# Decoder layer with routed experts on one core: the weight regions of two slots exchanged, and the pair loop split into untested and tested pairs

## The edit

The regions of w2 in the two slots change their former tenants: `x2` moves to region 1 and `mixT` to region 4. The first w2 (slot 0) is loaded in four parts, each after the two row tiles of `x2` that lie in its place have been stored and read by the norm; three parts go in between the tile stores, one after them. The second half of the last expert's w1 waits for the index list instead of for the first gather, and its w2 no longer waits for `x2`. On PE, DVE, ACT and POOL the loop over 80 pairs, each tested against `n_iters`, becomes 64 pairs without a test (there are at least 64 in any routing) and four groups of four, with a test for the group and one for each pair; the body stands twice in the program. Several semaphores of the sort before the loop become two (`sort_ready`, `sort_done`), in the same order, and are left out below.

```diff
...
         bias_b = early[:, D:D + NCAT]
         cos_s = early[:, D + NCAT:D + NCAT + NT * HD].rearrange("p (t d) -> p t d", t=NT)
         sin_s = early[:, D + NCAT + NT * HD:].rearrange("p (t d) -> p t d", t=NT)
-        reg_p, reg_w, reg_kv, reg_h = region(big, 0), region(big, 1), region(big, 3), region(big, 4)
+        reg_p, reg_w, reg_kv, reg_h = region(big, 0), region(big, 4), region(big, 3), region(big, 1)
         reg_qa, reg_qb = region(big, 2)[:, 0:4096], region(big, 2)[:, 4096:8192]
         reg_ka, reg_g = region(big, 5)[:, 0:2048], region(big, 5)[:, 2048:4096]
         hT = reg_h.rearrange("p (k n) -> p k n", k=KD)
...
 NPAD = 168
 NBLOCKS = S * TOPK // QB + NEXP
 PAIRS = NBLOCKS // 2
+SURE = S * TOPK // QB // 2
 ROWS = S + QB
 DG = D // NG
 FG = FF // NG
...
             return ctx.enter_context(nc.semaphore(name))
 
         bank = [ctx.enter_context(nc.psum_tensor(f"xbank{i}", [P, 512], F32)) for i in range(8)]
-        x2 = region(big, 4).rearrange("p (t n) -> p t n", t=NT)
-        mixT = region(big, 1).rearrange("p (k n) -> p k n", k=KD)
+        x2 = region(big, 1).rearrange("p (t n) -> p t n", t=NT)
+        mixT = region(big, 4).rearrange("p (k n) -> p k n", k=KD)
         wo_s = region(big, 3).rearrange("p (k n) -> p k n", k=KD)
         slots = big[:, :].rearrange("p (s r k n) -> p s r k n", s=2, r=3, k=4)
         w1k = [[slots[:, b, 0 if k < 4 else 2, k % 4, :] for k in range(KD)] for b in range(2)]
...
-        xn_out, acc_out = [sem("xn_out0"), sem("xn_out1")], sem("acc_out")
+        xn_out, acc_out = [sem("xn_out0"), sem("xn_out1")], [sem(f"acc_out{q}") for q in range(W2P)]
...
         gather_go, scatter_go = sem("gather_go"), sem("scatter_go")
         f_g, f_in, f_rms, f_ready, f_out = sem("f_g"), [sem(f"f_in{t}") for t in range(NT)], sem("f_rms"), sem("f_ready"), sem("f_out")
 
-        fin = [x2[:, t, :] for t in range(NT)]
+        fin = [region(big, 4)[:, t * D:(t + 1) * D] for t in range(NT)]
         fin_g, fin_junk = stage[:, 4 * D:5 * D], stage[:, 5 * D:6 * D]
 
         w1_d = a["w1"][0].rearrange("e (k p) n -> e k p n", p=P)
...
         N_ROUTE = (KD + 2) * 16
 
         raw_d = tab_d.rearrange("(r q) v -> r (q v)", q=QB)
+
+        def pairs(eng, n_iters, body):
+
+            with eng.Fori(0, SURE) as i:
+                body(i)
+            with eng.Fori(0, (PAIRS - SURE) // 4) as o:
+                with eng.If(o * 4 + SURE < n_iters):
+                    with eng.Fori(0, 4) as k:
+                        with eng.If(o * 4 + k + SURE < n_iters):
+                            body(o * 4 + k + SURE)
 
         def block_iters(eng):
 
...
             sp.wait_ge(setup, 2)
             sp.dma_start(xn_d[S:ROWS, :], junk[0:QB, :]).then_inc(zero_out, 16)
             sp.dma_start(acc_d[S:ROWS, :], junk[0:QB, :]).then_inc(zero_out, 16)
+            def first_w2(q):
+
+                sp.wait_ge(acc_out[q], 32)
+                sp.wait_ge(rms2_ready, 2 * q + 2)
+                sp.dma_start(w2q[0][q], w2_d[0, q]).then_inc(w2_in[q], 16)
             for t in range(NT):
                 sp.wait_ge(x2_done, 2 * (t + 1))
-                sp.dma_start(acc_d[t * P:(t + 1) * P, :], x2[:, t, :]).then_inc(acc_out, 16)
+                sp.dma_start(acc_d[t * P:(t + 1) * P, :], x2[:, t, :]).then_inc(acc_out[t // 2], 16)
                 sp.wait_ge(xn_ready, t + 1)
                 sp.dma_start(xn_d[t * P:(t + 1) * P, :], xn[t % 2]).then_inc(xn_out[t % 2], 16)
                 if t == 3:
...
                         first_w1(q)
                     sp.wait_ge(bias_out, 16 * (NG + 1))
                     load_bias(0, bias[0])
+                if t >= 3 and t % 2:
+                    first_w2(t // 2 - 1)
 
             sp.wait_ge(o_proj, 2 * NT)
-            for q in range(W2P):
-                sp.dma_start(w2q[0][q], w2_d[0, q]).then_inc(w2_in[q], 16)
 
             def load_last(k):
                 sp.wait_ge(w1_in[k], 16)
                 sp.dma_start(w1k[1][k], w1_d[NEXP - 1, k]).then_inc(w1_in[k], 16)
-            for k in range(4):
+            load_last(0)
+            first_w2(W2P - 1)
+            for k in range(1, 4):
                 load_last(k)
 
-            sp.wait_ge(xg_in[0], 16)
             for n in range(2):
                 sp.wait_ge(xn_out[n], 16 * NT // 2)
             sp.wait_ge(list_ready, 1)
+            sp.wait_ge(idx_ready, 1)
             for k in range(4, KD):
                 load_last(k)
             sp.wait_ge(bias_in, 16 * NG)
             load_bias(NEXP - 1, bias[1])
-
-            sp.wait_ge(acc_out, 16 * NT)
-            sp.wait_ge(rms2_ready, NT)
-            sp.wait_ge(xn_ready, NT)
             for q in range(W2P):
                 sp.wait_ge(w2_in[q], 16)
                 sp.dma_start(w2q[1][q], w2_d[NEXP - 1, q]).then_inc(w2_in[q], 16)
...
             for n in range(2):
                 pool.dma_start(spare[:, 8 + n:9 + n], eps_c[0:1, :]).then_inc(rows_added, 16)
             pool.wait_ge(zero_out, 32)
-            pool.wait_ge(acc_out, 16 * NT)
+            for q in range(W2P):
+                pool.wait_ge(acc_out[q], 32)
             for n in range(2):
                 pool.wait_ge(xn_out[n], 16 * NT // 2)
             pool.wait_ge(tab_out, 16 * NT * TOPK)
...
             gather(1, 1, False)
             gather(2, 0, True)
             gather(3, 1, True)
-            with pool.Fori(0, PAIRS) as i:
-                with pool.If(i < n_iters):
-                    gather(i * 2 + 4, 0, True)
-                    scatter(i * 2, 0)
-                    gather(i * 2 + 5, 1, True)
-                    scatter(i * 2 + 1, 1)
+            def pair(i):
+                gather(i * 2 + 4, 0, True)
+                scatter(i * 2, 0)
+                gather(i * 2 + 5, 1, True)
+                scatter(i * 2 + 1, 1)
+            pairs(pool, n_iters, pair)
             scatter(n_iters * 2, 0)
             for n in range(2):
                 pool.wait_ge(xg_in[n], n_iters * 16 + 32)
...
             n_iters = block_iters(act)
             act.wait_ge(idx_ready, 1)
             sigmoid(0)
-            with act.Fori(0, PAIRS) as i:
-                with act.If(i < n_iters):
-                    for m in range(2):
-                        sigmoid(i * 2 + (m + 1))
-                        weigh_y(i * 2 + m, m)
+            def pair(i):
+                for m in range(2):
+                    sigmoid(i * 2 + (m + 1))
+                    weigh_y(i * 2 + m, m)
+            pairs(act, n_iters, pair)
             weigh_y(n_iters * 2, 0)
             for t in range(NT):
                 act.wait_ge(f_in[t], 16)
...
             n_iters = block_iters(dve)
             swiglu(0, 0)
             turn_x(2, 0, 1)
-            with dve.Fori(0, PAIRS) as i:
-                with dve.If(i < n_iters):
-                    for m in range(2):
-                        n = i * 2 + (m + 1)
-                        add_b2(i * 2 + m, m)
-                        swiglu(n, 1 - m)
-                        turn_x(n + 2, 1 - m, i + (m + 1))
+            def pair(i):
+                for m in range(2):
+                    n = i * 2 + (m + 1)
+                    add_b2(i * 2 + m, m)
+                    swiglu(n, 1 - m)
+                    turn_x(n + 2, 1 - m, i + (m + 1))
+            pairs(dve, n_iters, pair)
             add_b2(n_iters * 2, 0)
             dve.wait_ge(f_g, 16)
             for t in range(NT):
...
             pe.wait_ge(list_ready, 1)
             pe.wait_ge(xT_ready, 1)
             up(0, 0, 16, range(0, 8))
-            with pe.Fori(0, PAIRS) as i:
-                with pe.If(i < n_iters):
-                    for m in range(2):
-                        n, b = i * 2 + (m + 1), 1 - m
-                        now = weights_of(n)
-                        pe.wait_ge(xT_ready, n + 1)
-                        pe.wait_ge(up_taken, n)
-                        up(n, b, now, range(0, 7))
-                        before = weights_of(i * 2 + m)
-                        down(i * 2 + m, m, before)
-                        up(n, b, now, range(7, 8))
+            def pair(i):
+                for m in range(2):
+                    n, b = i * 2 + (m + 1), 1 - m
+                    now = weights_of(n)
+                    pe.wait_ge(xT_ready, n + 1)
+                    pe.wait_ge(up_taken, n)
+                    up(n, b, now, range(0, 7))
+                    before = weights_of(i * 2 + m)
+                    down(i * 2 + m, m, before)
+                    up(n, b, now, range(7, 8))
+            pairs(pe, n_iters, pair)
             down(n_iters * 2, 0, weights_of(n_iters * 2))
 
 _INS = ["x", "attn_norm_g", "w_in", "b_in", "swa_sinks", "diff_lambda_q1", "diff_lambda_k1", "diff_lambda_q2", "diff_lambda_k2",
```

(19 more changed lines are left out.)

## The program it belongs to

```
x = x + mixed @ w_o
logits = rms_norm(x) @ router_w + router_b
top_vals, top_idx = top_k(logits, 4);  gates = softmax(top_vals)
# the (row, expert) pairs are sorted by expert and padded to blocks
for each block of rows of one expert e:
    h = xblk @ w1[e] + b1[e];  g, u = split(h)
    g = min(g, 7);  u = clip(u, -7, 7)
    y = (g * sigmoid(1.702 * g) * (u + 1)) @ w2[e] + b2[e]
    x[row] += gate * y
out = rms_norm(x) * final_norm_g
```

## Where the time went without the edit

| what | value |
|---|---|
| median of 3 runs | 2749.7 us (2749.29 to 2752.17) |
| the profiled execution | 2756.03 us, its span 2753.8 us |
| granted TensorE clock, mean | 0.944 |
| PE, DVE, ACT, POOL busy | 91%, 32%, 13%, 18% of the span |
| idle of PE in the up product, waiting for weights | 140.0 us, 78 times |
| first four w1 loads of the second half of slot 0 issued | 893.51 us |
| row numbers of the lists (`row_i`) written by VectorE | 978.07 us, for 0.16 us |
| `idx_all` and `gate_all` complete | 995.33 us, and 0.19 us more |
| first up product starts | 999.91 us |

### One profiled run, no edit

One profiled execution on the slowest core, in us unless ns is written; L12 is line 12 of the kernel. 1 busy time (PEld: TensorE's weight loads), 2 busy tenths in 40 slices (PEclk: granted clock), 3 DMA queues, 4 the chain that ended last, 5 costly groups with the idle time before them and its releaser, 6 DMA issues.

```text
span 2753.8 us, 56739 instructions
## 1 busy us (share of the span) xinstructions
PE 2501.9 (91%) x21774; PEld 1067.0 (39%) x21775; DVE 871.2 (32%) x2217; ACT 361.8 (13%) x919; POOL 509.2 (18%) x643
## 2 busy tenths in 40 slices
PE   8999899999999949879997997997997999989974
PEld 4644455644444513323332342332332333323421
DVE  4431456611012422222332332332332333323323
ACT  2000455410002300000000000000000000000002
POOL 0000000000001222212231222232231332322321
PEclk9999899999999969989998998998998999999987
DMA  4110000230014485999889969669529358374564
GB/s 145 61 46 0 8 9 1 64 113 23 15 67 144 139 300 192 392 398 361 335 326 390 359 222 393 213 215 385 194 55 375 88 197 308 94 274 144 173 246 145
DMA packets 148210, 523.90 MB, mean 190 GB/s; under 512 B 22064, under 2 KB 58576, under 8 KB 114224
## 3 DMA queue, kind: packets, MB, share of 16 engines
q1 hardware_dynamic: 116624, 484.27, 45.9%
q0 software_dynamic: 29280, 38.59, 7.1%
q10 hardware_dynamic: 2256, 0.39, 0.1%
HBM read 491.37 MB, written 32.54 MB: 190 GB/s over the span
## 4 chain that ended last, share of the span: by engine, by line
PE 50%; DMA 10%; SPq 7%; issue 2%; DVE 1%; POOL 0%; ACT 0%; DVEq 0%; ACTq 0%; POOLq 0%
PE xbank L1503 30%; PE xbank L1517 16%; DMA big<-in_w 8%; PE xbank L1455 3%; SPq L1051 3%; SPq L1041 2%; SPq L1046 1%; DMA acc_rows<-big 0%; DMA slot_rows<-big 0%; DVE big L1416 0%; PE xbank L1440 0%; PE xbank L1427 0%; POOL slot_rows L1078 0%; SPq L981 0%; DMA loop_s<-slot_rows,row_i 0%
## 5 line engine op out<-in xcount | busy, mean ns | idle before, releaser
L1503 PE MATMUL xbank<-big,loop_s 128*32 128x512 f32 x9280 | 1089.4, 616 | 145.2 <-DMA big<-in_w 140.0
L1503 PEld LDWEIGHTS xbank<-big,loop_s 128*32 128x32 f32 x9280 | 284.0, 112 | 856.3 <-issue 659.4
L1517 PE MATMUL xbank<-big,loop_s 128*32 128x256 f32 x9280 | 533.9, 382 | 9.9 <-issue 5.3
L1370 DVE TENSOR_TENSOR xbank<-xbank,biases 128x256 f32<-128x256 f32 x145 | 62.7, 432 | 1096.2 <-PE xbank L1517 1096.2
L1517 PEld LDWEIGHTS xbank<-big,loop_s 128*32 128x32 f32 x9280 | 289.4, 111 | 297.5 <-issue 106.3
L1165 ACT ACTIVATE loop_s<-loop_s 128x256 f32<-128x256 f32 x145 | 60.5, 417 | 1588.8 <-DVE loop_s L1382 1588.8
L1098 POOL DMA_INDIRECT acc_rows<-loop_s,idxs x145 | 232.0, 1600 | 122.6 <-POOL idxs L1095 111.5
L607 PE MATMUL pair<-big 128*128 128x512 f32 (+1 forms) x640 | 252.7, 550 | 0.0
L1095 POOL COPY idxs<-idx_all 128x1 int32 x145 | 47.6, 329 | 1019.2 <-ACT loop_s L1171 918.8
L1088 POOL DMA_INDIRECT loop_s<-xn_rows,idxg x148 | 148.1, 1001 | 121.4 <-POOL idxg L1085 109.9
L607 PEld LDWEIGHTS pair<-big 128*128 128x128 f32 x640 | 118.9, 190 | 114.0 <-issue 110.3
(11 more groups left out here) (229 smaller groups left out, 1679.6 us busy)
## 6 DMA issues: line engine op xcount, KB each, us to landing
big<-in_w SPq DMA_DIRECT2D x396, 1024.0 KB, 14.4
biases<-bias_rows SPq DMA_DIRECT2D x132, 96.0 KB
big<-in_x SPq DMA_DIRECT2D x16, 512.0 KB, 4.8
big<-in_w_in SPq DMA_DIRECT2D x4, 2048.0 KB, 7.9
big<-in_w_in SPq DMA_DIRECT2D x16, 512.0 KB, 3.9
big<-in_w_o SPq DMA_DIRECT2D x1, 4096.0 KB, 27.1
acc_rows<-big SPq DMA_DIRECT2D x8, 512.0 KB, 2.6
xn_rows<-big SPq DMA_DIRECT2D x8, 512.0 KB, 4.1
```

Of the source, the lines that this page charges most:

```text
L1503: ins = pe.matmul(up_bank[b][QB * c:QB * c + QB, :].rearrange("p (h k q) -> p h k q", h=2, q=QB), xT[b][:, QB * k:QB * k + QB], w1k[b][k]. ...
L1517: ins = pe.matmul(y_bank[b][QB * j:QB * j + QB, 0:DG], actT[b][:, QB * k:QB * k + QB], w2r[b][:, k, j * DG:(j + 1) * DG], start=(k == 0), ...
```

## A guess before measuring

Taken as bounds: the router's path to the slot list, the weight refill at DMA bandwidth, then TensorE in the pair loop. 4.2 + 5 + 1 = 10 us saved, less 0 to 2 us for the second copy: 2740 us, range 2730 to 2748.

## On the chip

The edit hardly moved the run time (-0.32%).

The changed kernel takes 2743.48 us (median of 7 runs, 2739.25 to 2748.74) beside 2750.91 us of the kernel before on the same chip (median of 7); the ratio is 0.9968, 95% interval 0.9958 to 0.9978. The profiled execution took 2739.72 us, its span is 2737.9 us. The two spans differ by 15.9 us, which is more than the medians do: 4.2 us of it were there before any changed load was issued (the second half of the first w1 goes out at 893.51 us before and at 889.27 us after), and 2.8 us come from the refills between about 1460 and 1550 us of the span.

What follows compares the result with a forecast made beforehand.

Steps and rivals of the forecast that it cites:

- the lead-in: Ahead of the pair loop: the refill starts sooner, 4.2 us by waiting for the index list, 5 us by early w2.
- The tests were to cost the pairs nothing: In the pair loop: TensorE loses nothing to tests in steady state, so dropping 64 is worth about zero.
- The second copy: In the pair loop: entering the body's second copy costs 1 or 2 us once; 0 to 2 us set aside.
- The end of the loop: At the last down: two skipped groups instead of eight empty iterations may give 1 us.
- The refill was to start 4.2 us sooner: Ahead of the loop: the refill waits for the index list (about 995.1), not the first gather; 4.2 us less.
- room for a late first block: At the first block: gathers sharing DMA may delay it some us; TensorE, busy 20.11 of 30 us, can absorb that.
- The last scatter of the lists: Before the refill: 2 to 3 MB of w2 sent early let the slot_rows scatter land sooner; 5 us taken, at most 7.
- The refill was to move with its start: Ahead of the loop: the refill is limited by DMA bandwidth (382 GB/s), so it and the later chain move with its start.

Runs made afterwards that it cites:

- the memory part alone: Changed kernel with the pair loop of before (80 pairs, each tested), its new w2 regions, early w2 and index-list wait kept: 2747.31 us, ratio 0.9980.
- the loop part alone: Kernel before with only the new pair loop (64 untested pairs, four tested groups), regions and loads as before: 2748.08 us, ratio 0.9986.

## Afterwards

### Why the prediction was right, and where its terms were off

The cause of the measured gain is that the refill of the two weight slots, which the loop can't do without and which runs at the full rate of DMA, ends 5.7 us sooner (the last weights arrive 161.3 us after a fixed load ahead of the change, where it was 167.0), and that the last down product starts 2.1 us sooner. Less 0.7 us for the entry into the second copy of the loop's body, that is 7.1 us, beside 7.4 us by the medians and 8.8 us (6.1 to 11.6) by the ratio 0.9968. With the memory part alone the kernel took 2747.31 us and with the loop part alone 2748.08 us, beside 2752.69 us before; only the first brought the refill forward (the last weights came after 162.0 us with it and after 168.5 us with the loop part), only the second the last down.

- Direction and size: 10 us less were forecast, 2740 us, and 2743.48 us came, inside 2730 to 2748. That the sum came this near is in part luck: the lead-in was taken 3.5 us too large and the end 1.1 us too small, and the two errors offset each other.
- The tests were to cost the pairs nothing: right. Stretches of the loop without a refill have the same length in all kernels, for instance 103.20 us, with tests or without, and at the end of an iteration TensorE loses nothing. The second copy, for which 0 to 2 us had been set aside, cost 0.15 us at its entry and 0.51 us at the entry into its second group of four pairs; the other kernels with the new loop show 0.16 to 0.19 and 0.46 to 0.51 us, and those with the old loop nothing. The Trainium skill, in Runtime: NRT & Kernel Launch, section Instruction fetch mechanics, says that a taken branch out of the window of prefetched instructions stalls until the target has been fetched. The two steps have the sign that this would give; no run here shows whether they come from the fetch or from the tests.
- The end of the loop: 1 us was forecast, and 2.1 us came. Skipping eight tested pairs kept TensorE idle for 5.30 us before the last down; with two skipped groups it is 3.24 us, which is the wait for VectorE's last transposition, so the skipping is hidden entirely.
- The refill was to start 4.2 us sooner because it waits for the index list and no longer for the gather of x: right but for 0.6 us. It starts 0.6 us behind the list, where it started 4.2 us behind it before, which is 3.6 us. With the wait for the gather put back alone the kernel took 2747.09 us; the refill started 4.0 us later and ended 3.2 us later. TensorE was to have room for a late first block, and that held too: the first gather took 6.68 us beside the weights instead of 2.74, and TensorE started its first block 3.5 us later for it, with no loss in the end.
- The last scatter of the lists was to land 5 us sooner because 2 MB of w2 are out of its way: this step failed in its mechanism. The scatter took 10.08 us instead of 10.62. Six of the eight megabytes still went out at the same place and covered it; with 4 MB of w1 held back as well it took 6.12 us. What the early w2 did gain came one step later: the fetch of the lists, which before still had weights beside it (DMA share 1.01 from 985 to 990 us of that trace), took 2.46 us instead of 5.73 (DMA share 0.37 from 980 to 985 us), and 5.55 us with all of w2 late again. Together the two moved the lists by 3.9 us, not by 5.
- The refill was to move with its start: right for three quarters. The start moved by 7.6 us and the end by 5.7: the same loads took 63.0 us instead of 61.2. In the three kernels whose first gather lies inside the refill they took 62.7 to 63.0 us, in the three where it lies ahead of it 61.2 to 62.2 us, so up to about 1 us belongs to the gathers (with their wait alone put back it is 62.2 us); the rest is no larger than the spread between kernels and its cause stays open. The SP queue's new wait of 4.1 us for the first block's bias left no hole in the DMA share that the stretches show (1.03 from 1000 to 1030 us).

So 9.2 us of the lead-in were forecast and 5.7 came, the end gave 1.1 us more than forecast, and the second copy cost 0.7 us. Open remains what else lies in the 3.9 us (1.4 to 6.3) that the loop part alone saved: the last down's start less the second copy makes 1.4 us of it. The length of the last down itself varied, as told below.

### What to carry to other kernels

Where a refill runs at the rate of DMA, ask when its first load can be issued and what must share DMA with it; the work that TensorE has in hand then hides a gather that lands late. Moving part of a load into idle DMA time only helps a small transfer if what remains no longer covers it: count the megabytes that are still under way when the small transfer is issued. Loop tests on an engine that was never idle at the end of an iteration cost nothing here while the loop ran (blocks of 10.32 us with and without them), and showed only where iterations were skipped with nothing left to do. A second copy of the body isn't free, though small: 0.7 us here, once.

### What the hardware showed that was not expected

- In a row of scatters of 8-byte pairs into DRAM, issued 1.27 to 2.8 us apart, the last can take longer to land than a single one: with all but 2 MB of the weights of this stretch held back, it landed after 6.12 us with a DMA share of 0.02 beside it, while the first of the last twelve in the kernel before landed after 2.4 us. The Trainium skill, in DMA: Bandwidth & Descriptors, section Anatomy of one DMA — SWDGE (gpsimd) path, gives a fixed cost of about 2 us for a transfer, most of it the receipt of the write. The 2.4 us are near that; the 6.12 us are three times as much, and what share of them is the scatters ahead in the row is not shown.
- The clock at a short idle: how long the last down product of TensorE takes goes by the granted clock over it. After 5.3 us of idle it took 5.74 and 5.42 us, with a mean granted clock of 0.63 and 0.67 over it; in both traces the clock had fallen from 1.00 (2.4 GHz) to 0.50 (1.2 GHz) during the idle. After 3.24 us of idle it took 3.66 us in two kernels, with a granted clock of 1.00 throughout, but 5.16 us in one other (0.71 over it) and 6.47 us in two more (0.56), with the same idle. So the same end of a kernel can cost 3 us more or less.
